# Eight of eleven down-projection chunks of an FFN as seven block products

## The chip, the cores and the metric

The kernel runs on one core of a Trainium2 chip. The metric is the device time of one execution in microseconds (us). The kernel before takes 2031.4 us, the median of three runs (2030.3 to 2031.6).

Engine names follow the profile: PE (TensorE, matrix products), ACT (ScalarE), DVE (VectorE), POOL (GpSimd) and SP (the queue that issues the weight transfers).

## The reference, cut to what matters

```python
def rmsnorm(x, g):
    x32 = x.astype(jnp.float32)
    y = x32 * lax.rsqrt(jnp.mean(x32 * x32, axis=-1, keepdims=True) + EPS)
    return (y * g.astype(jnp.float32)).astype(x.dtype)

def swiglu(x, wg, wu, wd):
    return (jax.nn.silu(x @ wg) * (x @ wu)) @ wd

for i in range(DEPTH):                       # DEPTH = 4
    x = x + 0.5 * rmsnorm(swiglu(rmsnorm(x, g[0]), ffn1_wg[i], ffn1_wu[i], ffn1_wd[i]), g[1])
    ... # the token mixer of the layer: convolution, attention, mLSTM, convolution
    x = x + 0.5 * rmsnorm(swiglu(rmsnorm(x, g[4]), ffn2_wg[i], ffn2_wu[i], ffn2_wd[i]), g[5])
```

x has 256 tokens of 1024 channels, all in float32; the inner width of an FFN, D_FF, is 2816. There are eight FFNs, two in each layer, and four mixers between them.

## The kernel before, in words

**Numbers.** PE multiplies values of a reduced float32 type. Each operand is therefore held as a high part, which is the value rounded to that type, and a low part, which is the rest. One product is three products: high by high, high by low, low by high (`products`, L504 to L508). ACT makes each high part by a copy, DVE makes each low part by a subtraction. For the weights these are `high` (L1103) and `low` (L1494), one of each for every piece.

**Weights.** All weights come from one stream of pieces of 128 x 2048 numbers (1 MB). SP transfers a piece into one of three slots of `raw`; `high` and `low` turn it into one of six slots of `w_high` and `w_low`. A slot of `raw` is given back when `low` of its piece is done (`piece_split`), a slot of `w_high` and `w_low` when the last product with the piece is done (`piece_used`). An FFN takes 33 pieces.

**An FFN.** The inner width is cut into 22 blocks of 128 columns. A block is 48 products of 256 columns: gate and up, 8 slices of channels, three products each. After a block ACT takes silu of the gate half (`silu_of`, L1147), DVE multiplies it by the up half (`times_up`, L1552; done is `h_ready`), and the result, h, is split as well (L1160, L1563; done is `hT_split`). Blocks 0 to 3 are computed the other way round (tokens as rows) and turned by PE afterwards (`transpose_h`, L632); their h is split out of PSUM (L1152, L1558). Blocks use the two PSUM banks 0 and 1 in turn, so that a block waits for the `times_up` of the block before the last one.

The down projection is cut into 11 chunks of 256 rows, two blocks of h each. A chunk (`down_both`) is two token tiles by two halves of 512 output columns by two slices of 128 rows: eight block products, three products each. The last one is cut into two of 256 columns, so a chunk is 21 products of 512 columns and 6 of 256. All chunks add to the four output banks 4 to 7. PE's order is: blocks 0 to 4, chunk 0, block 5, chunk 1, then a loop over units (block, block, chunk) for the chunks 2 to 7, then blocks 18 to 21, and last the chunks 8, 9, 10, output bank by output bank, 66 products up to the point where x is turned for the next sublayer.

**Order.** Each engine works through its own list in the order in which the code is written, and waits on semaphores there. The lists that matter are the functions `ffn` of PE, ACT and DVE, with `unit` in each for the loop.

## Time and profile before

| what | value |
|---|---|
| median of three runs | 2031.4 us (2030.3 to 2031.6) |
| profiled execution, first to last instruction (span) | 2029.3 us |
| what lies around the span, against the median | 2.1 us |
| PE busy | 2020.3 us, 100% of the span |
| DVE busy | 1202.4 us, 59% |
| ACT busy | 965.8 us, 48% |
| weight pieces transferred | 351 of 1 MB and 2 halves |
| mean granted TensorE clock | 0.999 of full speed |

The profile is that of one execution. A row of a timeline has a start in us from the beginning of the span, then the length, the engine, the line of the code, the operation and the tiles that it writes and reads. PE's products overlap each other: the length of a row is that of one product from its first to its last step, and what a product costs in a row of products is the distance between two starts. The table says that PE is busy all the time and the other engines about half of it; how much room they have at a given place is in the timelines, not in these shares.

### The profile page before, as it was taken

To read this page: it belongs to the slowest core of one execution; us is meant where nothing else is said; L and a number is where in the kernel's file an instruction comes from. 1 tells how busy PE (TensorE), PEld (TensorE's weight loads), DVE (VectorE), ACT (ScalarE), POOL (GpSimd) and SP (SyncE) were. 2 spreads that over 40 slices of the span, in tenths; PEclk is the share of its full clock that TensorE was granted. 3 is DMA by queue.
4 is the path that set the end of the run, shared out by engine and by line. 5 is a ranking of instruction groups with operands and counts; after the bars stand their busy time and mean duration, and the time that the engine had idled before them with its cause. 6 is when DMAs were issued, how large, how long until landed. Compare 5 with 4: busy or idle time off the path is not lost.

```text
span 2029.3 us, 36261 instructions
## 1 busy us (share of the span) xinstructions
PE 2020.3 (100%) x15078; PEld 1883.4 (93%) x15078; DVE 1202.4 (59%) x1335; ACT 965.8 (48%) x1176; POOL 26.5 (1%) x52
## 2 busy tenths in 40 slices
PE   9999999999999999999999999999999999999998
PEld 7999989998999999988998999998999999998998
DVE  6446675556545887766456555656456554676453
ACT  6444544444444665665444444645444444545442
POOL 0000000000000000000000000000000000000000
PEclk9999999999999999999999999999999999999999
DMA  8554646455554644436544655634544655555541
GB/s 319 203 193 158 249 153 242 186 187 208 187 191 161 224 171 164 150 126 249 187 186 172 223 187 188 226 138 177 204 186 166 228 189 196 192 196 194 205 186 63
DMA packets 56270, 386.08 MB, mean 190 GB/s; under 512 B 6752, under 2 KB 7136, under 8 KB 11232
## 3 DMA queue, kind: packets, MB, share of 16 engines
q1 hardware_dynamic: 52416, 372.07, 49.7%
q10 hardware_dynamic: 3744, 12.39, 1.9%
q8 instruction: 88, 1.44, 0.3%
q14 instruction: 22, 0.18, 0.0%
HBM read 383.39 MB, written 1.05 MB: 189 GB/s over the span
## 4 chain that ended last, share of the span: by engine, by line
PE 98%; DVE 1%; issue 0%; DMA 0%; ACT 0%; POOL 0%; DVEq 0%; POOLq 0%
PE ps L506 24%; PE ps L508 24%; PE ps L507 24%; PE ps L512 6%; PE ps L514 6%; PE ps L513 6%; PE ps L525 2%; PE ps L528 2%; PE ps L531 2%; PE ps L547 1%; PE ps L863 0%; PE ps L632 0%; PE ps L839 0%; DVE w_low L1494 0%; PE ps L874 0%
## 5 line engine op out<-in xcount | busy, mean ns | idle before, releaser
L1494 DVE TENSOR_TENSOR w_low<-raw,w_high 128x2048 fp32r<-128x2048 f32 x351 | 801.8, 2290 | 312.9 <-ACT w_high L1103 312.8
L1103 ACT ACTIVATE w_high<-raw 128x2048 fp32r<-128x2048 f32 x351 | 668.8, 1911 | 50.9 <-DMA raw<-stream 41.3
L506 PE MATMUL ps<-xT_both,w_high 128*128 128x256 f32 x2304 | 638.0, 277 | 0.0
L507 PE MATMUL ps<-xT_both,w_high 128*128 128x256 f32 x2304 | 637.0, 276 | 0.0
L508 PE MATMUL ps<-xT_both,w_low 128*128 128x256 f32 x2304 | 636.8, 276 | 0.0
L507 PEld LDWEIGHTS ps<-xT_both,w_high 128*128 128x128 f32 x2304 | 433.2, 188 | 0.0
L506 PEld LDWEIGHTS ps<-xT_both,w_high 128*128 128x128 f32 x2304 | 432.7, 188 | 0.0
L508 PEld LDWEIGHTS ps<-xT_both,w_low 128*128 128x128 f32 x2304 | 432.5, 188 | 0.0
L1147 ACT ACTIVATE region<-ps 128x256 f32<-128x256 f32 x176 | 67.4, 383 | 663.0 <-PE ps L508 641.8
L506 PE MATMUL ps<-w_high,oT_hi 128*128 128x512 f32 (+1 forms) x896 | 337.6, 377 | 0.0
L508 PE MATMUL ps<-w_high,oT_lo 128*128 128x512 f32 (+1 forms) x896 | 335.6, 375 | 0.0
L507 PE MATMUL ps<-w_low,oT_hi 128*128 128x512 f32 (+1 forms) x896 | 335.6, 375 | 0.0
L1552 DVE TENSOR_TENSOR region<-region,ps 128x256 f32<-128x256 f32 x176 | 74.0, 421 | 343.1 <-ACT region L1147 342.9
L512 PE MATMUL ps<-xT_both,w_high 128*128 128x256 f32 x736 | 207.3, 282 | 0.0
L514 PE MATMUL ps<-xT_both,w_high 128*128 128x256 f32 x736 | 204.7, 278 | 0.0
L513 PE MATMUL ps<-xT_both,w_low 128*128 128x256 f32 x736 | 204.7, 278 | 0.0
L508 PEld LDWEIGHTS ps<-w_high,oT_lo 128*128 128x128 f32 x896 | 168.4, 188 | 30.6
L506 PEld LDWEIGHTS ps<-w_high,oT_hi 128*128 128x128 f32 x896 | 168.5, 188 | 30.1 <-issue 0.3
L507 PEld LDWEIGHTS ps<-w_low,oT_hi 128*128 128x128 f32 x896 | 168.6, 188 | 29.3
L512 PEld LDWEIGHTS ps<-xT_both,w_high 128*128 128x128 f32 x736 | 138.7, 188 | 0.7
L513 PEld LDWEIGHTS ps<-xT_both,w_low 128*128 128x128 f32 x736 | 138.5, 188 | 0.0
L514 PEld LDWEIGHTS ps<-xT_both,w_high 128*128 128x128 f32 x736 | 138.3, 188 | 0.0
(180 smaller groups left out, 1827.3 us busy)
## 6 DMA issues: line engine op xcount, KB each, us to landing
raw<-stream SPq DMA_DIRECT2D x351, 1024.0 KB, 4.8
gain<-gains ACTq DMA_DIRECT2D x23, 512.0 KB, 5.0
x<-x_in SPq DMA_DIRECT2D x2, 512.0 KB, 4.5
raw<-stream SPq DMA_DIRECT2D x2, 512.0 KB, 6.3
region<-rope_in SPq DMA_DIRECT2D x1, 512.0 KB, 6.1
out<-x SPq DMA_DIRECT2D x1, 512.0 KB, 2.6
att_mask<-att_mask_in SPq DMA_DIRECT2D x1, 320.0 KB, 6.2
out<-x SPq DMA_DIRECT2D x1, 256.0 KB, 2.1
```

Source lines behind the costliest of these rows:

```text
L506: nc.tensor.matmul(acc, lh, rh, start=start, stop=False)
L507: nc.tensor.matmul(acc, lh, rl, start=False, stop=False)
L508: return nc.tensor.matmul(acc, ll, rh, start=False, stop=stop)
L512: nc.tensor.matmul(acc, lh, rh, start=start, stop=False)
L513: nc.tensor.matmul(acc, ll, rh, start=False, stop=False)
L514: return nc.tensor.matmul(acc, lh, rl, start=False, stop=stop)
L525: nc.tensor.matmul(acc, xT_high()[:, k, tok], w_high[:, slot, cols], start=k == 0, stop=False)
L528: nc.tensor.matmul(acc, xT_low()[:, k, tok], w_high[:, slot, cols], start=False, stop=False)
L1103: nc.scalar.activation(w_high[:, p % RING, :], raw[:, p % RAW, :], ACT.Copy).then_inc(piece_high, 1)
L1147: nc.scalar.activation(silu[:, i % 2, :], ps[:, GU_BANK + i % 2, 0:SEQ], ACT.Silu).then_inc(silu_done, 1)
L1494: nc.vector.tensor_tensor(w_low[:, p % RING, :], raw[:, p % RAW, :], w_high[:, p % RING, :], ALU.subtract).then_inc(piece_split, 1)
L1552: nc.vector.tensor_tensor(h[:, i % 2, :], silu[:, i % 2, :], ps[:, GU_BANK + i % 2, SEQ:2 * SEQ], ALU.mult).then_inc(h_ready, 1)
```

## The change

The chunks 0 to 7 of each FFN are computed by Strassen's scheme in the form of Winograd: a chunk is a product of a matrix of h of 2 by 2 blocks (two token tiles, two slices of rows) with one of weights of 2 by 2 blocks (two slices of rows, two halves of columns), and seven block products do instead of eight. The blocks that are multiplied are sums: of h (`sum_h`, three DVE instructions for a chunk) and of weights (`sum_w`, three DVE instructions). Three of the seven products take a weight block as it is (`corner`: its high and low parts are made by `corners_high` and `corners_low`), four take a sum (`sums_high` and `sums_low`). Each of the seven products adds up in a PSUM bank of its own over the eight chunks. After chunk 7 they are put together into the four output banks (`first_part_out` on ACT, `join` with seven instructions on DVE), and the chunks 8, 9 and 10 add to those as before.

As seven banks are taken, blocks 4 to 18 use bank 0 alone, and a block waits for the `times_up` of the block right before it. A unit of PE's loop is now block, three products of the chunk, block, four products of the chunk. The loop runs twice over two units, and two more units are written out behind it. The split of h is made for a whole chunk at once (896 columns) instead of block by block.

```diff
+SEVENS = 8
+SEVEN = ((1, 1, "corner", 0), (6, 3, "corner", 2), (7, 7, "corner", 1), (4, 2, "sum", 3), (5, 5, "sum", 0),
+         (2, 6, "sum", 2), (3, 4, "sum", 1))
+SEVEN_SPLIT = 3
+def gu_bank(i):
+    return GU_BANK + (i % 2 if i < EARLY or i >= BLOCKS - 4 else 0)
...
 # PE
-                def bank_free(i):
-                    if i >= 2:
+                def bank_free(i, turn=0):
+                    if i == BLOCKS - 3:
+                        pe.wait_ge(first_copied, ffn_no(sub) + 1)
+                    elif EARLY < i <= BLOCKS - 4:
+                        pe.wait_ge(h_ready, h0 + i + 4 * turn)
+                    elif i >= 2:
                         pe.wait_ge(h_ready, h0 + i - 1)
...
+                def seven(c, first, last, turn=0):
+                    p = w0 + down_piece(c)
+                    if first == 0:
+                        pe.wait_ge(hT_split, s0 + c + 1 + 2 * turn)
+                        weights_ready(p + RING * turn)
+                    for bank, row, kind, col in SEVEN[first:last]:
+                        if c == 0 and bank == T_BANK + 1:
+                            pe.wait_ge(hT_copied, 2 * ffn_no(sub) + 2)
+                        tok, cols = half_of(c, row, row + 1), slice(col * HALF, (col + 1) * HALF)
+                        if kind == "corner":
+                            rh, rl = corner[:, c % 2, 0, cols], corner[:, c % 2, 1, cols]
+                        else:
+                            rh, rl = w_high[:, p % RING, cols], w_low[:, p % RING, cols]
+                        done = products(ps[:, bank, :], oT_hi_flat[:, tok], oT_lo_flat[:, tok], rh, rl, c == 0,
+                                        c == SEVENS - 1)
+                    if last == len(SEVEN):
+                        done.then_inc(piece_used, 1)
...
-                    block(2 * c + 3, w0 + block_piece(2 * c + 3), turn, 4 * turn)
-                    down_both(c, turn)
+                    seven(c, 0, SEVEN_SPLIT, turn)
+                    block(2 * c + 3, w0 + block_piece(2 * c + 3), turn)
+                    seven(c, SEVEN_SPLIT, len(SEVEN), turn)
...
                             if t == 0 and half == 0:
+                                if c == SEVENS:
+                                    pe.wait_ge(joined, 7 * (ffn_no(sub) + 1))
                                 pe.wait_ge(hT_split, s0 + splits_up_to(FT * c + 1))
...
 # ACT
+            def seven_h_high(sub, c, turn=0):
+                act.wait_ge(h_sum, 3 * (sevens_before(sub) + c + 1 + 2 * turn))
...
+                nc.scalar.activation(oT_hi_flat[:, half_of(c, 1, 8)], h_all[:, c % 2, 1:8, :].rearrange("p a b -> p (a b)"),
                                      ACT.Copy).then_inc(hT_high_done, 1)
+            def corners_high(sub, c, turn=0):
+                p = w_of(sub) + down_piece(c)
+                act.wait_ge(raw_landed[p % RAW], 16 * (p // RAW + 1) + 32 * turn)
...
+                nc.scalar.activation(corner[:, c % 2, 0, :], raw[:, p % RAW, HALF:4 * HALF], ACT.Copy).then_inc(corner_high, 1)
+            def sums_high(sub, c, turn=0):
+                p = w_of(sub) + down_piece(c)
+                act.wait_ge(w_sum, 3 * (sevens_before(sub) + c + 1 + 2 * turn))
+                act.wait_ge(piece_used, p - RING + 1 + RING * turn)
+                nc.scalar.activation(w_high[:, p % RING, :], sums, ACT.Copy).then_inc(piece_high, 1)
...
+            def first_part_out(sub):
+                act.wait_ge(piece_used, free_part(sub, SEVENS - 1))
+                nc.scalar.activation(sums[:, 0:HALF], ps[:, 1, :], ACT.Copy).then_inc(first_copied, 1)
...
 # DVE
+            def sum_h(sub, c, turn=0):
+                n, rows = 3 * (sevens_before(sub) + c + 2 * turn), h_all[:, c % 2, :, :]
...
+                nc.vector.tensor_tensor(rows[:, 4, :], rows[:, 0, :], rows[:, 1, :], ALU.subtract).then_inc(h_sum, 1)
+                dve.wait_ge(h_sum, n + 1)
+                nc.vector.tensor_tensor(rows[:, 5:7, :], rows[:, 0:8:4, :], rows[:, 2:3, :].to_broadcast([P, 2, P]),
+                                        ALU.add).then_inc(h_sum, 1)
+                dve.wait_ge(h_sum, n + 2)
+                nc.vector.tensor_tensor(rows[:, 7, :], rows[:, 3, :], rows[:, 6, :], ALU.subtract).then_inc(h_sum, 1)
+            def seven_h_low(sub, c, turn=0):
+                dve.wait_ge(hT_high_done, H_SPLITS * ffn_no(sub) + c + 1 + 2 * turn)
+                nc.vector.tensor_tensor(oT_lo_flat[:, half_of(c, 1, 8)], h_all[:, c % 2, 1:8, :].rearrange("p a b -> p (a b)"),
+                                        oT_hi_flat[:, half_of(c, 1, 8)], ALU.subtract).then_inc(hT_split, 1)
+            def sum_w(sub, c, turn=0):
...
+                nc.vector.tensor_tensor(to[:, 0:2, :], part[:, BLOCK_B12:BLOCK_B12 + 1, :].to_broadcast([P, 2, HALF]),
+                                        part[:, BLOCK_B11:BLOCK_B22 + 1, :], ALU.subtract).then_inc(w_sum, 1)
+                dve.wait_ge(w_sum, n + 1)
+                nc.vector.tensor_tensor(to[:, 2, :], part[:, BLOCK_B22, :], to[:, 0, :], ALU.subtract).then_inc(w_sum, 1)
+                dve.wait_ge(w_sum, n + 2)
+                nc.vector.tensor_tensor(to[:, 3, :], to[:, 2, :], part[:, BLOCK_B21, :], ALU.subtract).then_inc(w_sum, 1)
+            def corners_low(sub, c, turn=0):
...
+                nc.vector.tensor_tensor(corner[:, c % 2, 1, :], raw[:, p % RAW, HALF:4 * HALF], corner[:, c % 2, 0, :],
+                                        ALU.subtract)
+            def sums_low(sub, c, turn=0):
+                p = w_of(sub) + down_piece(c)
+                dve.wait_ge(piece_high, p + 1 + RING * turn)
+                nc.vector.tensor_tensor(w_low[:, p % RING, :], sums, w_high[:, p % RING, :], ALU.subtract).then_inc(piece_split, 1)
...
+            def join(sub):
+                n = 7 * ffn_no(sub)
+                u = [sums[:, i * HALF:(i + 1) * HALF] for i in range(4)]
+                dve.wait_ge(first_copied, ffn_no(sub) + 1)
+                nc.vector.tensor_tensor(u[1], ps[:, 2, :], u[0], ALU.add).then_inc(joined, 1)
+                nc.vector.tensor_tensor(ps[:, 6, :], ps[:, 6, :], u[0], ALU.add).then_inc(joined, 1)
... # five more of 512 columns; outputs in banks 4 to 7
```

The lists of ACT and DVE are written anew. First, **ACT at the start of the first FFN**, from the copy of piece 4 on. Before:

```order
L1103 ACTIVATE w_high<-raw 128x2048 x2
L1147 ACTIVATE region<-ps 128x256
L1103 ACTIVATE w_high<-raw 128x2048 x2
L1147 ACTIVATE region<-ps 128x256
L1152 ACTIVATE oT_hi<-ps 128x512
L1103 ACTIVATE w_high<-raw 128x2048
```

Now (`xn` holds the sums of the weights, L1217 is `corners_high`, L1224 is `sums_high`, L1207 is `seven_h_high`, L1193 is `silu_of`):

```order
L1149 ACTIVATE w_high<-raw 128x2048
L1217 ACTIVATE corner<-raw 128x1536
L1224 ACTIVATE w_high<-xn 128x2048
L1193 ACTIVATE region<-ps 128x256
L1149 ACTIVATE w_high<-raw 128x2048
L1193 ACTIVATE region<-ps 128x256
L1198 ACTIVATE region<-ps 128x512
L1217 ACTIVATE corner<-raw 128x1536
L1207 ACTIVATE oT_hi<-region 128x896
```

The silu of block 2 (the first L1193 here) stands behind `sums_high` of chunk 0, which waits for DVE.

Second, **DVE at the same place**, before (L1494 is `low`, L1552 `times_up`, L1558 the split of the h of a chunk):

```order
L1494 TENSOR_TENSOR w_low<-raw,w_high 128x2048 x2
L1552 TENSOR_TENSOR region<-region,ps 128x256
L1494 TENSOR_TENSOR w_low<-raw,w_high 128x2048 x2
L1552 TENSOR_TENSOR region<-region,ps 128x256
L1558 TENSOR_TENSOR oT_lo<-ps,oT_hi 128x512
```

Now, from `corners_low` of chunk 0 to the split of its h (L1680 to L1685 are `sum_w`, L1661 to L1666 `sum_h`, L1671 `seven_h_low`, L1691 `corners_low`, L1698 `sums_low`):

```order
L1691 TENSOR_TENSOR corner<-raw,corner 128x1536
L1698 TENSOR_TENSOR w_low<-xn,w_high 128x2048
L1651 TENSOR_TENSOR region<-region,ps 128x256
L1593 TENSOR_TENSOR w_low<-raw,w_high 128x2048
L1651 TENSOR_TENSOR region<-region,ps 128x256
L1661 TENSOR_TENSOR region<-region 128x128
L1663 TENSOR_TENSOR region<-region 128x256
L1666 TENSOR_TENSOR region<-region 128x128
L1680 TENSOR_TENSOR xn<-raw 128x1024
L1683 TENSOR_TENSOR xn<-raw,xn 128x512
L1685 TENSOR_TENSOR xn<-xn,raw 128x512
L1671 TENSOR_TENSOR oT_lo<-region,oT_hi 128x896
```

Ahead of the split of h of chunk 0 now stand the sums of its h and the sums of the weights of chunk 1; ahead of the `times_up` of block 2 stand the sums, the corners and the low parts of chunk 0.

Third, **DVE in one unit of the loop** (two blocks and a chunk), before:

```order
L1552 TENSOR_TENSOR region<-region,ps 128x256
L1493 REGISTER_ALU
L1494 TENSOR_TENSOR w_low<-raw,w_high 128x2048
L1563 TENSOR_TENSOR oT_lo<-region,oT_hi 128x256
L1548 REGISTER_ALU
L1552 TENSOR_TENSOR region<-region,ps 128x256
L1493 REGISTER_ALU
L1494 TENSOR_TENSOR w_low<-raw,w_high 128x2048
L1563 TENSOR_TENSOR oT_lo<-region,oT_hi 128x256
L1493 REGISTER_ALU
L1494 TENSOR_TENSOR w_low<-raw,w_high 128x2048
```

Now (the first of the two units written out behind the loop; in the loop register instructions stand between):

```order
L1651 TENSOR_TENSOR region<-region,ps 128x256
L1593 TENSOR_TENSOR w_low<-raw,w_high 128x2048 x2
L1680 TENSOR_TENSOR xn<-raw 128x1024
L1683 TENSOR_TENSOR xn<-raw,xn 128x512
L1685 TENSOR_TENSOR xn<-xn,raw 128x512
L1651 TENSOR_TENSOR region<-region,ps 128x256
L1661 TENSOR_TENSOR region<-region 128x128
L1663 TENSOR_TENSOR region<-region 128x256
L1666 TENSOR_TENSOR region<-region 128x128
L1691 TENSOR_TENSOR corner<-raw,corner 128x1536
L1671 TENSOR_TENSOR oT_lo<-region,oT_hi 128x896
L1698 TENSOR_TENSOR w_low<-xn,w_high 128x2048
```

Between the two `times_up` of a unit stand five instructions now, behind the second one six, where two and one or two stood before.

## Rows read from the trace of the kernel before

**Rows 1.** The page: span, busy time of the engines, shares of the chain of waits.

```profile
span 2029.3 us, 36261 instructions
...
PE 2020.3 (100%) x15078; PEld 1883.4 (93%) x15078; DVE 1202.4 (59%) x1335; ACT 965.8 (48%) x1176; POOL 26.5 (1%) x52
...
PE 98%; DVE 1%; issue 0%; DMA 0%; ACT 0%; POOL 0%; DVEq 0%; POOLq 0%
```

**Rows 2.** Timeline of PE, second FFN: chunk 7, block 18, last chunks, next turn.

```profile
423.88 0.39 PE L506 MATMUL ps<-w_high,oT_hi 128*128 128x512 f32 x1
...
429.37 0.29 PE L506 MATMUL ps<-xT_both,w_high 128*128 128x256 f32 x1
...
451.14 0.39 PE L506 MATMUL ps<-w_high,oT_hi 128*128 128x512 f32 x1
...
466.12 1.03 PE L547 MATMUL ps<-ident,xn 128*128 128x128 f32 x8
```

**Rows 3.** Groups by line and form: busy us, mean ns | idle before, releaser.

```profile
L1494 DVE TENSOR_TENSOR w_low<-raw,w_high 128x2048 fp32r<-128x2048 f32 x351 | 801.8, 2290 | 312.9 <-ACT w_high L1103 312.8
L1103 ACT ACTIVATE w_high<-raw 128x2048 fp32r<-128x2048 f32 x351 | 668.8, 1911 | 50.9 <-DMA raw<-stream 41.3 <-PE ps L508 6.3 <-PE ps L514 2.6
L1552 DVE TENSOR_TENSOR region<-region,ps 128x256 f32<-128x256 f32 x176 | 74.0, 421 | 343.1 <-ACT region L1147 342.9
L1147 ACT ACTIVATE region<-ps 128x256 f32<-128x256 f32 x176 | 67.4, 383 | 663.0 <-PE ps L508 641.8 <-PE ps L531 20.6
L1160 ACT ACTIVATE oT_hi<-region 128x256 fp32r<-128x256 f32 x144 | 58.3, 405 | 28.7 <-PE ps L508 24.3 <-DVE region L1552 4.4
L1558 DVE TENSOR_TENSOR oT_lo<-ps,oT_hi 128x512 fp32r<-128x512 f32 x16 | 11.0, 688 | 0.5
L1152 ACT ACTIVATE oT_hi<-ps 128x512 fp32r<-128x512 f32 x16 | 9.5, 594 | 0.0
```

**Rows 4.** Timeline of DVE in a head of the mLSTM: two instructions that depend.

```profile
1341.80 0.17 DVE L1886 TENSOR_SCALAR region<-region 128x2 f32<-128x2 f32 x1
1342.00 0.16 DVE L1888 TENSOR_TENSOR region<-region 128x2 f32<-128x2 f32 x1
```

**Rows 5.** Timeline of all engines, second FFN: end of block 5, silu, `times_up`.

```profile
320.10 0.29 PE L506 MATMUL ps<-xT_both,w_high 128*128 128x256 f32 x1
...
325.56 0.39 PE L506 MATMUL ps<-w_high,oT_hi 128*128 128x512 f32 x1
325.76 0.38 ACT L1147 ACTIVATE region<-ps 128x256 f32<-128x256 f32 x1 [3.17 <-PE ps L508]
326.17 0.42 DVE L1552 TENSOR_TENSOR region<-region,ps 128x256 f32<-128x256 f32 x1 [1.26 <-ACT region L1147]
```

**Rows 6.** Busy time of each engine in one unit; columns: stretch, length, engines, clock, DMA share, GB/s.

```profile
363.80:380.20 16.40, 16.40 (x125) 15.57 (x124) 8.31 (x8) 6.79 (x7) 0.00 (x0) 1.00 0.52 192
```

**Rows 7.** DMA issues: the weight pieces; count, KB, median us to landing.

```profile
raw<-stream SPq DMA_DIRECT2D x351, 1024.0 KB, 4.8
```

**Rows 8.** Timeline of DVE and ACT, second FFN, start: `low` of pieces 4, 5; `times_up` 2.

```profile
297.52 3.71 ACT L1103 ACTIVATE w_high<-raw 128x2048 fp32r<-128x2048 f32 x2
299.46 4.49 DVE L1494 TENSOR_TENSOR w_low<-raw,w_high 128x2048 fp32r<-128x2048 f32 x2 [1.38 <-ACT w_high L1103]
303.87 0.41 DVE L1552 TENSOR_TENSOR region<-region,ps 128x256 f32<-128x256 f32 x1
```

**Rows 9.** Timeline of PE, second FFN: h of block 2 turned, block 4, chunk 0.

```profile
308.50 0.38 PE L632 MATMUL ps<-ident,region 128*128 128x128 f32 x2
308.64 0.36 PE L506 MATMUL ps<-xT_both,w_high 128*128 128x256 f32 x1
...
314.38 0.38 PE L632 MATMUL ps<-ident,region 128*128 128x128 f32 x2
314.52 0.47 PE L506 MATMUL ps<-w_high,oT_hi 128*128 128x512 f32 x1
```

**Rows 10.** Timeline of DVE, second FFN, end: the split of h of block 21.

```profile
452.67 0.43 DVE L1563 TENSOR_TENSOR oT_lo<-region,oT_hi 128x256 fp32r<-128x256 f32 x1 [0.48 <-ACT oT_hi L1160]
```

More of the change, by code:

```diff
@@ L686, in ffn @@
                 transpose_h(3)
-                down_both(0)
+                seven(0, 0, len(SEVEN))
                 block(5, w0 + block_piece(5))
-                down_both(1)
-                with pe.Fori(0, (CHUNKS - 5) // 2) as turn:
+                seven(1, 0, len(SEVEN))
+                with pe.Fori(0, (SEVENS - 4) // 2) as turn:
                     unit(2, turn)
                     unit(3, turn)
+                for c in range(SEVENS - 2, SEVENS):
+                    unit(c)
                 for i in range(BLOCKS - 4, BLOCKS):
@@ L1264, in ffn @@
                     load_gains(sub)
[L1265 to L1266 removed]
                 silu_of(sub, 5)
+                corners_high(sub, 2)
+                seven_h_high(sub, 2)
+                sums_high(sub, 2)
                 high(w0 + 11)
[L1269 to L1271 removed]
+                with act.Fori(0, (SEVENS - 4) // 2) as turn:
                     unit(2, turn)
                     unit(3, turn)
[L1274 to L1278 removed]
+                unit(SEVENS - 2)
+                silu_of(sub, BLOCKS - 6)
+                high(w0 + 27)
+                silu_of(sub, BLOCKS - 5)
+                chunk_high(sub, SEVENS)
+                high(w0 + 28)
+                first_part_out(sub)
+                high(w0 + 29)
+                silu_of(sub, BLOCKS - 4)
+                h_high(sub, BLOCKS - 4)
+                high(w0 + 30)
+                high(w0 + 31)
+                silu_of(sub, BLOCKS - 3)
+                h_high(sub, BLOCKS - 3)
+                high(w0 + 32)
+                silu_of(sub, BLOCKS - 2)
+                h_high(sub, BLOCKS - 2)
+                high(w0 + FFN_PIECES)
+                silu_of(sub, BLOCKS - 1)
+                h_high(sub, BLOCKS - 1)
                 high(w0 + FFN_PIECES + 1)
@@ L1638, in ffn, with unit @@
                 w0 = w_of(sub)
-                def unit(c, turn):
+                def unit(c, turn=0):
                     p = w0 + block_piece(2 * c + 2)
                     times_up(sub, 2 * c + 2, turn)
-                    low(p + 5, turn)
-                    h_low(sub, 2 * c + 2, turn)
+                    low(p + 3, turn)
+                    low(p + 4, turn)
+                    sum_w(sub, c + 1, turn)
                     times_up(sub, 2 * c + 3, turn)
-                    low(p + 6, turn)
-                    h_low(sub, 2 * c + 3, turn)
-                    low(p + 7, turn)
+                    sum_h(sub, c + 1, turn)
+                    corners_low(sub, c + 1, turn)
+                    seven_h_low(sub, c + 1, turn)
+                    sums_low(sub, c + 1, turn)
@@ L1650, in ffn @@
                 times_up(sub, 1)
                 low(w0 + 4)
-                low(w0 + 5)
+                sum_w(sub, 0)
+                corners_low(sub, 0)
+                sums_low(sub, 0)
                 times_up(sub, 2)
                 low(w0 + 6)
-                low(w0 + 7)
                 times_up(sub, 3)
-                early_h_low(sub, 0)
+                sum_h(sub, 0)
+                sum_w(sub, 1)
+                seven_h_low(sub, 0)
+                times_up(sub, 4)
+                corners_low(sub, 1)
@@ L1658, in ffn @@
+                sums_low(sub, 1)
+                sum_h(sub, 1)
                 low(w0 + 8)
-                times_up(sub, 4)
-                early_h_low(sub, 1)
+                seven_h_low(sub, 1)
                 low(w0 + 9)
-                h_low(sub, 4)
-                low(w0 + 10)
                 times_up(sub, 5)
-                low(w0 + 11)
-                h_low(sub, 5)
-                low(w0 + 12)
-                with dve.Fori(0, (CHUNKS - 5) // 2) as turn:
+                sum_h(sub, 2)
@@ L1669, in ffn @@
+                sum_w(sub, 2)
+                seven_h_low(sub, 2)
+                corners_low(sub, 2)
+                sums_low(sub, 2)
+                with dve.Fori(0, (SEVENS - 4) // 2) as turn:
                     unit(2, turn)
                     unit(3, turn)
-                for i in range(BLOCKS - 4, BLOCKS):
-                    times_up(sub, i)
-                    if i < BLOCKS - 1:
-                        low(w0 + block_piece(i) + 5)
-                    h_low(sub, i)
+                unit(SEVENS - 2)
@@ new lines, in ffn @@
+                times_up(sub, BLOCKS - 6)
+                low(w0 + 26)
+                low(w0 + 27)
+                times_up(sub, BLOCKS - 5)
+                chunk_low(sub, SEVENS)
+                low(w0 + 28)
+                join(sub)
+                times_up(sub, BLOCKS - 4)
+                low(w0 + 29)
+                h_low(sub, BLOCKS - 4)
+                low(w0 + 30)
+                times_up(sub, BLOCKS - 3)
+                low(w0 + 31)
+                h_low(sub, BLOCKS - 3)
+                low(w0 + 32)
@@ L1676, in ffn @@
+                times_up(sub, BLOCKS - 2)
+                h_low(sub, BLOCKS - 2)
+                low(w0 + FFN_PIECES)
+                times_up(sub, BLOCKS - 1)
+                h_low(sub, BLOCKS - 1)
                 low(w0 + FFN_PIECES + 1)
```

180 lines of the change are left out of this document (102 added, 78 removed).

## Prediction

> **What bounds the kernel now.** I read the busy times first, then the chain of waits: PE is busy over its whole span and holds 98% of the chain [rows 1]. So the time is the length of PE's list, and a change gains only what it takes out of that list, less the holes that it opens. I then read timelines, one engine at a time, at three places of the second FFN: its start, one unit of the loop, its end. What is to be seen in each is how long before PE needs a result it is ready.
>
> **What PE loses.** A chunk before is 27 products; chunk 7 runs from 423.88 to the first product of block 18 at 429.37, 5.49 us [rows 2]. The chunk now is 21 products of 512 columns. The price of one is the distance of two starts in a long row of them: 66 products between 451.14 and 466.12, 14.98 us, are 0.227 us each [rows 2]. So the chunk costs 4.77 us and 0.72 us are saved; with 8 chunks in 8 FFNs that is 64 x 0.72 = 46.1 us. Blocks stay at 48 products, 5.46 us (320.10 to 325.56) [rows 5].
>
> A rule speaks against this size. The row of 66 products says 0.227 us for a product of 512 columns [rows 2]. The Trainium skill (TensorE: Matmul & The Clock Gate, section Back-to-back issue gap) gives about 131 ns per product of 512 columns in a sustained stream of weight loads and products. By that figure 27 products less 21 would give an estimate of 64 x 3 x 0.131 = 25 us in place of some 46, and with the holes below the kernel would stay at its old time. The trace measures this very thing, so I keep its number and give the rule no chance of its own.
>
> **Prices of what is added.** None of this is on PE; it matters where PE waits for it. On DVE, 256 columns take 0.42, 512 take 0.69, 2048 take 2.29 us [rows 3], which is 1.044 ns a column; so 128 take 0.29, 896 take 1.09, 1024 take 1.22, 1536 take 1.75. A following instruction that doesn't depend starts 0.08 before the end (two of 2.29 take 4.49 [rows 8]), one that depends 0.03 after it [rows 4]. On ACT 512 take 0.59 and 2048 take 1.91 [rows 3], so 896 take 0.92 and 1536 1.47; the next starts 0.1 before the end [rows 8]. From one engine to the next I count 0.03 to 0.04 (silu ends 326.14, `times_up` starts 326.17), and silu starts 0.20 after the end of its block [rows 5].
>
> Two forms aren't in the trace. One is the first instruction of `sum_w`, with an operand that is read twice: 1.22 as 1024 plain columns, at least 0.69 as 512, at most 2.29 as 2048 [rows 3]. The other is a DVE instruction that writes PSUM (three of the seven in `join`, 512 columns): 0.69 like the one that reads PSUM, at least 0.42 (256 columns), at most 1.22 (1024 columns by the same slope) [rows 3]. I take 1.22 and 0.69, the rows of the same number of columns.
>
> **The loop.** Times from the start of a unit's first block A. A ends at 5.46, three products of the chunk (9 x 0.227) at 7.50, block B at 12.96, four products at 15.69.
> - silu of A is done at 6.04, `times_up` at 6.49. B, which now needs this very result as there is one bank, wants it at 7.50: 1.0 to spare, where two banks left a block.
> - DVE then does two `low` to 10.9 and the three instructions of `sum_w` (1.22 + 0.69 + 0.69, with gaps) to 13.5. silu of B ends at 13.55, `times_up` at 14.0; wanted by the next block at 15.69: 1.7 to spare.
> - Then `sum_h` (0.29 + 0.42 + 0.29) to 15.1, `corners_low` to 16.75, `seven_h_low` to 17.8, `sums_low` to 20.0. ACT's part (`sums_high` 13.5 to 15.4, `seven_h_high` to 16.2) is ahead of that. The next chunk starts at 15.69 + 5.46 = 21.15: 1.1 to spare.
> - DVE is free from 20.0 to the next `times_up` at 21.8. It works 14.0 of 15.7 us, where it was 8.31 of 16.40 [rows 6]; ACT 8.9.
> - Transfers: the chunk's slot of `raw` comes free at 20.0, that is 4.3 into the next unit, and 4.8 us later [rows 7], at 9.1, the next chunk is there; `sum_w` wants it at 10.9.
> So the loop gets through without a hole; the number of pieces and SP's list are unchanged.
>
> **The start of each FFN** (times of the second one). Before, `low` of pieces 4 and 5 ended at 303.95 and `times_up` of block 2 followed at once, 303.87 to 304.28; PE wanted it at 308.50, when it turns h [rows 8, 9]. Now `low` of piece 4 ends at 301.75, `sum_w` at 304.33, `corners_low` at 306.0; `sums_high` runs on ACT from 304.37 to 306.28, `sums_low` to 308.6, and only then `times_up` of block 2, to 308.95. silu of block 2 has waited behind `sums_high` as well. PE waits 0.5 us.
> Behind it, without a gap: `low` of piece 6 to 311.15, `times_up` 3 to 311.5, `sum_h` to 312.5, `sum_w` of chunk 1 to 315.05, `seven_h_low` of chunk 0 to 316.06. PE wants that 6.02 us after it turned h of block 2 (308.50 to 314.52 [rows 9]), at 315.05: it waits 1.05.
> DVE goes on: it waits for silu of block 4, which stands behind `sums_high` of chunk 1 on ACT (to 317.0), does `times_up` 4 to 317.74, then `corners_low` 1, `sums_low` 1, `sum_h` 1, `low` 8, `seven_h_low` 1 (325.8; PE wants it at 326.4), `low` 9, `times_up` 5 (328.35), `sum_h` 2, `sum_w` 2, `seven_h_low` 2, `corners_low` 2, `sums_low` 2 to 336.9. PE has then done chunk 0 (316.1 to 320.9), block 5, chunk 1, block 6 and wants chunk 2 at 336.6: 0.35. Sum 1.9 us.
>
> **The end of each FFN** (from the start of block 16). `low` of piece 28 ends at 18.8; `join` follows, seven instructions at 0.60 to 0.69, to 23.0. PE wants `join` only at 37.5, behind blocks 18 to 21. But `times_up` of block 18, due at 21.8, stands behind `join` and ends at 23.4, and the rest is moved with it: `low` 29 to 25.6, which frees the slot for piece 32; that lands 4.8 later at 30.4, its high part is there at 32.3, `low` 32 at 34.6; `times_up` 20 at 35.0, `high` 33 on ACT 35.3 to 37.2, `low` 33 to 39.6, `times_up` 21 to 39.9, `h_high` to 40.35, `h_low` to 40.8. PE wants that behind 12 products, at 37.53 + 2.73 = 40.26: 0.55 us. Before, `h_low` was done at 453.10 and wanted at 451.14 + 2.73 = 453.87, 0.77 to spare [rows 2, 10]. The rest of the joint between two sublayers moves along.
>
> **The sum.** Each restart after a hole costs some 0.1 (the first product behind transposes is 0.08 longer than the usual 0.39 [rows 2, 9]); with four holes an FFN loses 1.9 + 0.55 + 0.4 = 2.85 us, eight lose 22.8. The profiled execution spans 2029.3 and lies 2.1 us below the median of the runs: 2029.3 + 2.1 - 46.1 + 22.8 = 2008.1 us. Bounds: `sum_w` stands three times ahead of the last hole of the start, so each 0.1 us on its first instruction is worth up to 0.3 us an FFN. At 2.29 the three add 3.2 us, 26 in all, to 2034; at 0.69 they take away 1.6, or 13 in all, to 1995. PSUM writes at 1.22 add 1.6 to the end, 13 in all; at 0.42 they take 0.55, 4 in all.
>
> **Rivals.**
> - No holes: about 2031.4 - 46.1 = 1985. For it: DVE and ACT wait for each other and for PE in the rows, and each of my holes is a margin of 0.35 to 1.05 us over some 15 us of DVE work. Against: at the start DVE's instructions stand end to end from 301.7 to 316.1. Chance 0.12.
> - The loop is bound by DVE. The chain from the end of B to `sums_low` takes 7.05 us and has 8.2. If it takes over 8.2, each 0.1 us beyond costs 6 units x 8 = 48 times that, 4.8 us. From 0.49 beyond (a chain of 8.7, 23% over mine) the remaining 23.3 us are gone. For it: 14.0 of 15.7 us is little room, and register instructions stand between. Against: the durations spread little and the loop before had such instructions too. Chance 0.14, half of it without a gain: 2015 to 2045.
> - Slower products. Block 4, right behind transposes and a wait, took 5.74 us (308.64 to 314.38) where block 5 took 5.46 [rows 5, 9]. If the 14 blocks per FFN that now wait for the one before them all ran so, 14 x 8 x 0.28 = 31 us would be added: 2039, slower than before. It decides from 11 of the 14 blocks on (23.3 / 8 / 0.28). For it: the wait is new, and 1 us ahead of need instead of a block. Against: blocks behind a chunk of 512 columns run at 5.46 in the loop, and here each stands behind one. Chance 0.07.
> - `join` comes too late because its PSUM writes are far beyond my bound: above some 3 us each it would hold the last chunks. Chance 0.03; 2020 to 2035.
> - The change doing other than it says, in the number of products, I exclude: the lists show 21 products in a chunk.
>
> **How the numbers follow.** My forecast, holes at both ends of each FFN and none in the loop, has 0.64 and gives 2008, by itself 1996 to 2022. About 0.2% of the time, 4 us, is what can be told from no change. Faster: 0.64 + 0.12 + half of 0.14 + part of the late `join`, 0.84. Within 4 us: 0.05. Slower: slower products and the rest of the loop's case, 0.11. The range of 1988 to 2034 takes in the bounds of the two unknown forms and the milder half of the loop's case, reaches towards the no-hole case, and leaves some 0.2 outside.
>
> **What would show it.** In the profile after, PE's busy time should fall by 46 us against the span, and the share of PE in the chain below 98%, with DVE in its place. The starts of blocks in the loop should lie 7.50 and 8.19 us apart. Holes of PE should stand ahead of the transposes of h of block 2, of chunk 0, of chunk 2, and behind 12 products of the last chunks, each of the size above. DVE should be busy 14.0 us in a unit. I am wrong if a unit takes over 15.8 us, if a block takes over 5.5, or if the holes at the start sum to under 1 or over 4 us.

## The result: 4.6 us faster where 23 were forecast

The kernel before ran in 2031.38 us (median of nine runs), the changed one in 2026.83; the ratio is 0.9979, with a 95% interval of 0.9969 to 0.9988. The forecast was 2008.1. The sign is right, the size is a fifth of what was forecast.

The page of the changed kernel, span, busy times and shares of the chain of waits; these are the lines that answer to [rows 1]:

```profile
span 2024.4 us, 35859 instructions
...
PE 2005.5 (99%) x14694; PEld 1864.8 (92%) x14694; DVE 1573.7 (78%) x1783; ACT 1093.8 (54%) x1208; POOL 26.6 (1%) x52
...
PE 91%; DVE 6%; ACT 2%; issue 1%; DMA 1%; SPq 0%; POOL 0%; DVEq 0%; POOLq 0%; ACTq 0%
```

384 products are gone, as they should, but PE's busy time fell by 14.8 us and not by 46. PE still reads 99% busy, and that number cannot say why. The Trainium skill (Perfetto Trace Analysis, section Identifying the Most-Contended Engine) warns that TensorE's busy share is no good measure of how near a kernel is to its limit; both traces agree, since 99 to 100% covers a loss of 27 us here.

The timeline of PE in the second FFN of the changed kernel: block, three products, block, four products, block; then block 18 and the first of the last chunks (start, duration, line):

```profile
379.16 0.28 PE L551 MATMUL ps<-xT_both,w_high 128*128 128x256 f32 x1
...
384.81 0.39 PE L551 MATMUL ps<-corner,oT_hi 128*128 128x512 f32 x1
...
386.85 0.28 PE L551 MATMUL ps<-xT_both,w_high 128*128 128x256 f32 x1
...
392.50 0.39 PE L551 MATMUL ps<-w_high,oT_hi 128*128 128x512 f32 x1
...
395.22 0.28 PE L551 MATMUL ps<-xT_both,w_high 128*128 128x256 f32 x1
...
427.36 0.28 PE L551 MATMUL ps<-xT_both,w_high 128*128 128x256 f32 x1
...
449.97 0.39 PE L551 MATMUL ps<-w_high,oT_hi 128*128 128x512 f32 x1
```

The groups of three and four products take 2.04 and 2.72 us, 4.76 together, against 5.49 for a chunk in [rows 2]: the saving is there. But each block takes 5.65 us (379.16 to 384.81), where it took 5.46 [rows 5], and the four blocks in a row take 22.61 where they took 21.77 (429.37 to 451.14 [rows 2]). These four have no chunk between them and no wait that ended late; still all 192 products are slower, by 4%.

Two groups of instructions, of the kernel before and of the changed one, show the same over all FFNs (count | busy us, mean ns | idle before). Before:

```profile
L506 PE MATMUL ps<-xT_both,w_high 128*128 128x256 f32 x2304 | 638.0, 277 | 0.0
```

After:

```profile
L551 PE MATMUL ps<-xT_both,w_high 128*128 128x256 f32 x2304 | 647.8, 281 | 0.0
```

Four nanoseconds in the mean look like nothing, but products overlap: what counts is the distance of two starts, 5.46 / 48 = 0.1137 us before and 5.65 / 48 = 0.1178 after.

For the whole execution I summed these distances by kind of product. A distance over 0.30 us counts as one product, and the rest of it as a hole:

| kernel | chunks, us | blocks (6912 products), us | other products, us | holes, us | all, us |
|---|---|---|---|---|---|
| before | 569.5 | 786.8 | 654.7 | 11.4 | 2022.4 |
| after | 523.3 | 814.0 | 656.3 | 23.8 | 2017.4 |
| difference | -46.2 | +27.2 | +1.6 | +12.4 | -5.0 |

The blocks gave back 27.2 of the 46.2 us, and holes and the rest 14. So the question is what slowed the blocks.

### The profile page after: what moved, and what is told of

It reads as the page before. It is cut to its first block, busy times and chain, and to the rows that moved or that the text cites. A ratio compares the mean times of both kernels' runs of the same rounds, so it can differ in the third digit from the quotient of the medians.

```text
span 2024.4 us, 35859 instructions
## 1 busy us (share of the span) xinstructions
PE 2005.5 (99%) x14694; PEld 1864.8 (92%) x14694; DVE 1573.7 (78%) x1783; ACT 1093.8 (54%) x1208; POOL 26.6 (1%) x52
## 4 chain that ended last, share of the span: by engine, by line
PE 91%; DVE 6%; ACT 2%; issue 1%; DMA 1%; SPq 0%; POOL 0%; DVEq 0%; POOLq 0%; ACTq 0%
PE ps L551 22%; PE ps L553 22%; PE ps L552 22%; PE ps L557 6%; PE ps L559 6%; PE ps L558 6%; DVE w_low L1593 2%; PE ps L573 1%; PE ps L576 1%; PE ps L570 1%; PE ps L592 1%; DVE xn L1680 1%; DVE w_low L1698 1%; ACT w_high L1149 1%; ACT w_high L1224 1%
## 5 line engine op out<-in xcount | busy, mean ns | idle before, releaser
L1593 DVE TENSOR_TENSOR w_low<-raw,w_high 128x2048 fp32r<-128x2048 f32 x287 | 651.4, 2288 | 133.8 <-ACT w_high L1149 133.7
L551 PE MATMUL ps<-xT_both,w_high 128*128 128x256 f32 x2304 | 647.8, 281 | 0.0
L553 PE MATMUL ps<-xT_both,w_low 128*128 128x256 f32 x2304 | 647.2, 281 | 0.0
L552 PE MATMUL ps<-xT_both,w_high 128*128 128x256 f32 x2304 | 647.2, 281 | 0.0
L1149 ACT ACTIVATE w_high<-raw 128x2048 fp32r<-128x2048 f32 x287 | 546.5, 1911 | 44.2 <-DMA raw<-stream 34.6
L1193 ACT ACTIVATE region<-ps 128x256 f32<-128x256 f32 x176 | 67.3, 383 | 365.5 <-PE ps L553 356.9
L551 PE MATMUL ps<-w_high,oT_hi 128*128 128x512 f32 x576 | 226.3, 393 | 0.0
L553 PE MATMUL ps<-w_high,oT_lo 128*128 128x512 f32 x576 | 224.4, 390 | 0.0
L552 PE MATMUL ps<-w_low,oT_hi 128*128 128x512 f32 x576 | 224.3, 389 | 0.0
L557 PE MATMUL ps<-xT_both,w_high 128*128 128x256 f32 x736 | 207.2, 282 | 0.0
L558 PE MATMUL ps<-xT_both,w_low 128*128 128x256 f32 x736 | 204.7, 278 | 0.0
L559 PE MATMUL ps<-xT_both,w_high 128*128 128x256 f32 x736 | 204.7, 278 | 0.0
L1224 ACT ACTIVATE w_high<-xn 128x2048 fp32r<-128x2048 f32 x64 | 122.7, 1917 | 53.9 <-DVE xn L1685 53.9
L1698 DVE TENSOR_TENSOR w_low<-xn,w_high 128x2048 fp32r<-128x2048 f32 x64 | 146.4, 2287 | 2.5 <-ACT w_high L1224 2.5
L553 PEld LDWEIGHTS ps<-w_high,oT_lo 128*128 128x128 f32 x576 | 108.1, 188 | 22.7
```

The costliest lines, as they stand in the source:

```text
L551: nc.tensor.matmul(acc, lh, rh, start=start, stop=False, skip_group_check=goes_on)
L552: nc.tensor.matmul(acc, lh, rl, start=False, stop=False, skip_group_check=goes_on)
L553: return nc.tensor.matmul(acc, ll, rh, start=False, stop=stop, skip_group_check=goes_on)
L557: nc.tensor.matmul(acc, lh, rh, start=start, stop=False)
L558: nc.tensor.matmul(acc, ll, rh, start=False, stop=False)
L559: return nc.tensor.matmul(acc, lh, rl, start=False, stop=stop)
```

## The experiments

Three theories. **Kick**: before, a chunk ended in six products of 256 columns, as `down` cut its very last product in two; the change dropped that cut, so each block is now entered straight from products of 512 columns, and its products then stay at the wider distance (the forecasts call the distance of two starts the pitch). **Wait**: with one bank, a block waits for a result that is ready 0.9 us ahead, and PE's queue gets too little lead. **Load**: VectorE is busy 13.65 of 16.06 us in a unit and hampers PE's reads.

The times of e1, e2, m3, e5, e6 and e7 are medians of four executions, those of the others come from one execution each. The sums by kind of product are always those of the profiled execution.

**e1: the cut put back into the changed kernel**, at the end of every group (chunks 1 to 7):

```diff
+                        if c and bank == SEVEN[last - 1][0]:
+                            for part in range(2):
+                                some = slice(part * 256, part * 256 + 256)
+                                done = products(ps[:, bank, some], oT_hi_flat[:, tok], oT_lo_flat[:, tok],
+                                                rh[:, some], rl[:, some], False, ...)
+                            continue
```

> The changed kernel, with the last product of every group of seven (chunks 1 to 7) that a block follows cut into two of 256 columns, as the kernel before had it at a chunk's end. Kick theory (blocks entered straight from products of 512 columns keep the pitch of 0.1178 us, those entered by way of 256-column products the one of 0.1133): blocks 6 to 21 take 5.45 us where they took 5.65, 16 x 0.20 x 8 = 26 us less; the 13 cuts per FFN cost 13 x 8 x 0.04 = 4 us and some holes come back (chunk 2 and end, up to 6 us): about 2010 us, 2004 to 2014. Wait theory (the one-bank wait ends only 0.9 us ahead of a block, and the sequencer's small lead is what slows the products) and load theory (VectorE at 85% busy slows the reads of SBUF): blocks stay at 5.65, time 2027 to 2031.

Measured: 2019.62 us, ratio 0.9932 (0.9916 to 0.9949). Blocks 6 to 21 go to 5.46, block 5, which stands behind the uncut chunk 0, stays at 5.65; together they sum to 788.7 us, 25.3 less than after, as the kick theory has it; the cuts cost 4.9 us, as priced. The miss is in the holes, 41.0 us for 23.8, in a profiled execution that was the slowest of the four (2014.76 to 2023.90). The waits of PE in e1 (engine, line waited for: us, times, longest):

```profile
PE ps L551 <- DVE oT_lo L1730: 9.3, 7, 3.2
PE ps L551 <- DVE oT_lo L1677: 7.3, 8, 1.0
PE ps L683 <- DVE region L1657: 4.4, 9, 1.6
```

The first is new: it is the hole at an FFN's end, which the slow blocks had covered. Its place in the second FFN of e1, on PE and DVE:

```profile
448.50 2.29 DVE L1599 TENSOR_TENSOR w_low<-raw,w_high 128x2048 fp32r<-128x2048 f32 x1 [1.38 <-ACT w_high L1155]
450.71 0.41 DVE L1657 TENSOR_TENSOR region<-region,ps 128x256 f32<-128x256 f32 x1
451.61 0.43 DVE L1730 TENSOR_TENSOR oT_lo<-region,oT_hi 128x256 fp32r<-128x256 f32 x1 [0.48 <-ACT oT_hi L1247]
...
449.73 0.39 PE L553 MATMUL ps<-w_high,oT_lo 128*128 128x512 f32 x1
452.09 0.50 PE L551 MATMUL ps<-w_high,oT_hi 128*128 128x512 f32 x1 [1.98 <-DVE oT_lo L1730]
```

The last `times_up` stands behind a `w_low` of the next sublayer, and behind 12 products PE's next one starts 2.4 us later, where 0.23 is usual. Not all of the 41.0 us is waiting. In two of the seven places, behind waits of 3.23 and 1.93 us, the granted clock fell to 0.50 (the level of 1.2 GHz), and 23 products lay up to 0.43 us apart, some 4.5 us more; the wait of 1.98 us above brought no such fall. The longer one (columns as in [rows 6]):

```profile
635.70:642.00 6.30, 6.26 (x15) 4.91 (x16) 4.94 (x4) 3.70 (x4) 0.00 (x0) 0.50 0.62 215
```

**e2: the cut taken out of the kernel before**, nothing else:

```diff
-                            if t == 1 and half == 1 and j == FT - 1:
-                                for part in range(2):
-                                    ...
-                                continue
```

> The kernel before, with the cut of a chunk's last product into two of 256 columns taken out; nothing else of the change. Kick theory: blocks 5 to 21 of each FFN go from 5.45 to 5.65 us, 17 x 0.20 x 8 = 27 us more, less 64 x 0.04 = 3 us for the cut: about 2055 us. Wait theory and load theory: neither the waits nor VectorE's work are changed, blocks stay at 5.45, time 2028 to 2031.

Measured: 2056.21 us, 24.5 more than before (ratio 1.0122, 1.0105 to 1.0139); blocks sum to 814.6 us (+27.8), chunks to 566.4 (-3.1), holes stay at 11.5. Its group reads as that of after:

```profile
L506 PE MATMUL ps<-xT_both,w_high 128*128 128x256 f32 x2304 | 648.2, 281 | 0.0
```

VectorE's work (1202.1 us busy for 1202.4) and, within 0.4 us, PE's waits are those of the kernel before. Wait and load theory gave 2028 to 2031 and cannot make this: the cut alone carries the 27 us.

**e3: fewer columns in the weight sums** (16 for 512 and 1024, so the products use stale numbers):

```diff
-                nc.vector.tensor_tensor(to[:, 2, :], part[:, BLOCK_B22, :], to[:, 0, :], ALU.subtract)...
+                nc.vector.tensor_tensor(to[:, 2, 0:16], part[:, BLOCK_B22, 0:16], to[:, 0, 0:16], ALU.subtract)...
```

> The changed kernel, with the three sums of weight blocks per chunk cut to 16 columns each (so the sums' products use stale numbers): VectorE loses about 3 of its 13.7 busy us per unit of 16.06. Load theory: blocks 5.45 to 5.55 us, time about 2000 to 2012. Kick theory and wait theory: blocks stay at 5.65; only holes at an FFN's start shrink, time 2012 to 2027.

Measured: 2012.59 us. VectorE's busy time fell to 1444.2 us, and the blocks did not move (814.0 us, 281 ns). What fell are the holes, to 11.0, the value of before. The waits of PE in after:

```profile
PE ps L551 <- DVE oT_lo L1671: 7.7, 8, 1.5
PE ps L683 <- DVE region L1651: 2.8, 8, 0.4
```

In e3 the first of these lines is gone, and of the second one wait of 0.4 us is left, as in the kernel before. So the load theory falls (e2 had slow blocks with VectorE at 59%, too), and the 12 us of added holes go with the weight sums, which stand ahead of h's work at an FFN's start.

**e4: the cut only behind the first three products** of each seven (`and last == SEVEN_SPLIT` added to e1's condition).

> The changed kernel with the cut of e1 only at the end of the first three of the seven products (chunks 2 to 7), that is ahead of blocks 7, 9, 11, 13, 15 and 17 alone. Kick theory: within one loop these blocks take 5.45 us and those behind the last four products (8, 10, 12, ...) stay at 5.65; 6 x 0.20 x 8 = 10 us less, 2 us for the cuts: about 2019 us. Load theory and wait theory: both kinds stay at 5.65, time 2027 to 2030.

Measured: 2021.98 us. The starts of PE, second FFN:

```profile
385.32 0.28 PE L551 MATMUL ps<-corner,oT_hi 128*128 128x256 f32 x1
...
386.04 0.29 PE L551 MATMUL ps<-xT_both,w_high 128*128 128x256 f32 x1
...
391.49 0.39 PE L551 MATMUL ps<-w_high,oT_hi 128*128 128x512 f32 x1
...
394.23 0.28 PE L551 MATMUL ps<-xT_both,w_high 128*128 128x256 f32 x1
...
399.88 0.39 PE L551 MATMUL ps<-corner,oT_hi 128*128 128x512 f32 x1
```

Within one loop, the block behind six products of 256 columns takes 5.45 us (386.04 to 391.49), the next one, behind products of 512, 5.65 (394.23 to 399.88), and so on in turn up to block 17. Each entry into a block decides it anew.

**m2: the same cut in the first product of a group** (`SEVEN[first]` for `SEVEN[last - 1]`).

> The changed kernel with the same cut into six products of 256 columns, the same count of instructions and the same waits as e1, but in the first product of each group instead of the last, so that products of 512 columns stand between it and the block. Kick theory: blocks stay at 5.65 us and the cuts cost 13 x 8 x 0.04 = 4 us: 2028 to 2032. If it is the count of instructions or a longer lead of the queue that speeds the blocks: 5.46, time as e1, 2014 to 2020.

Measured: 2033.74 us; blocks 814.4 us. With as many instructions as e1 and the same waits, but products of 512 columns between the cut and the block, nothing is won and the cut is paid (chunks 529.3); the time is 2 us above the kick theory's range.

**m1 and m3: two products of 256 columns in place of six**; only the third of the last product's matmuls is cut:

```diff
+                        if c and bank == SEVEN[last - 1][0]:
+                            nc.tensor.matmul(ps[:, bank, :], oT_hi_flat[:, tok], rh, ...)
+                            nc.tensor.matmul(ps[:, bank, :], oT_hi_flat[:, tok], rl, ...)
+                            for part in range(2):
+                                some = slice(part * 256, part * 256 + 256)
+                                done = nc.tensor.matmul(ps[:, bank, some], oT_lo_flat[:, tok], rh[:, some], ...)
+                            continue
```

> The changed kernel, with only the third of the three matmuls of a group's last product cut in two of 256 columns (so two products of 256 columns stand ahead of a block instead of e1's six). If two are enough to bring a block to its quicker pitch: blocks 6 to 21 take 5.46 us, time as e1, 2014 to 2020. If the quick pitch has to be found within several 256-column products before the block's first wait: blocks stay at 5.65, 2026 to 2029.

> The kernel of m1 once more (two products of 256 columns ahead of each block, nothing else), timed in rounds: kick theory: the one profile of m1 had blocks 6 to 21 at the quick pitch and 2011.7 us; 2010 to 2015 us. Against the kernel before the change (2031.6) that is what the change is worth when its blocks keep their pitch; the load and wait theories have no room for it (2026 to 2029).

Measured: 2011.73 us (m1, under its range of 2014 to 2020) and 2013.05 (m3), ratio 0.9914 (0.9896 to 0.9932). Two are nearly always enough: the blocks of m3 sum to 789.3 us, the cuts cost 2.3 us for e1's 4.9. Of the 128 blocks 6 to 21 of m3, three stay at 5.65, each of them a block 7; in m1 five of the eight blocks 7 do. With six narrow products (e1) none did. Why block 7 is the exception is not shown. In the profiled execution of m3, which took 2011.03 us:

| kernel | chunks, us | blocks, us | other, us | holes, us |
|---|---|---|---|---|
| m3 less before | -43.9 | +2.5 | +1.0 | +19.6 |

**m4: a block's waits taken ahead of the last three products** of the group (`bank_free` and `weights_ready` called in `seven`, not in `block`).

> The changed kernel without any cut; the two waits of a block (for its bank and for its weights) are taken ahead of the last three products of 512 columns instead of ahead of the block's first product, so that the step from 512 to 256 columns carries no wait. Rival form of the wait theory (it is a wait at that very step that slows the block): blocks 6 to 18 take 5.46 us, about 2003 to 2014. Kick theory (it is the step in width itself): blocks stay at 5.65 us, 2025 to 2029.

Measured: 2026.55 us, blocks 812.9. Second FFN:

```profile
354.95 0.28 PE L551 MATMUL ps<-xT_both,w_high 128*128 128x256 f32 x1
...
360.42 0.39 PE L551 MATMUL ps<-w_high,oT_hi 128*128 128x512 f32 x1
...
379.16 0.28 PE L551 MATMUL ps<-xT_both,w_high 128*128 128x256 f32 x1
...
384.82 0.39 PE L551 MATMUL ps<-corner,oT_hi 128*128 128x512 f32 x1
```

With no wait at the step in width most blocks stay at 5.65 (379.16), so it isn't the wait that slows them. But two of the sixteen blocks 6 to 21 of this FFN, as the one at 354.95, ran at 5.45 to 5.47 with no narrow product ahead; over all eight FFNs it is five of 128. What set these five is not settled.

**m5: the third matmul cut into 384 and 128 columns** instead of 256 and 256.

> As m1, but the third matmul of a group's last product is cut into 384 and 128 columns instead of twice 256. If anything narrower than 512 columns ahead of a block brings its quick pitch: blocks 6 to 21 at 5.46 us, 2010 to 2016. If it must be products of the block's own width: blocks stay at 5.65, 2026 to 2030.

Measured: 2016.66 us, just above the first range. A block takes 5.51 us:

```profile
376.82 0.33 PE L551 MATMUL ps<-xT_both,w_high 128*128 128x256 f32 x1
...
382.34 0.39 PE L551 MATMUL ps<-corner,oT_hi 128*128 128x512 f32 x1
```

Its products run 0.113 apart behind the first ones, so the narrower products need not have the block's width.

**e5, e6, e7: the holes.** e5 is e1 with h of the last block ahead of the next sublayer's first piece:

```diff
                 h_low(sub, BLOCKS - 2)
-                low(w0 + FFN_PIECES)
                 times_up(sub, BLOCKS - 1)
                 h_low(sub, BLOCKS - 1)
+                low(w0 + FFN_PIECES)
                 low(w0 + FFN_PIECES + 1)
```

(ScalarE's list in the same way.)

> e1 with one more edit: at an FFN's end ScalarE and VectorE take the last block's h (silu, product, high and low part) ahead of the next sublayer's first piece of weights instead of behind it. In e1 the last products waited 2.4 us for the low part of the last h, which ended at 451.6 + 0.4 us behind a low part of weights of 2.3 us; here it should end near 449.2, before the products at 449.9 want it. Kick theory with the wait read rightly: blocks at 5.46 as in e1, the 2.4 us hole goes to under 0.4, 8 x 2.0 to 2.3 = 16 to 18 us less than e1: about 2003 us, 2000 to 2008. If the wait at the end is really for the join or for the weights (rival reading), the hole stays and the time is e1's, 2015 to 2020.

Measured: 2016.20 us, 13 above the forecast. The hole behind 12 products is gone, but the pieces that were put back now stand ahead of the norm, and PE waits there:

```profile
PE ps L592 <- DVE xn L1634: 7.6, 7, 1.5
```

e6 is e5 with the start put in another order as well, ScalarE's list to match, and chunk 0's last product cut too:

```diff
                 sum_w(sub, 0)
+                times_up(sub, 2)
                 corners_low(sub, 0)
                 sums_low(sub, 0)
-                times_up(sub, 2)
                 ...
                 sum_h(sub, 0)
+                seven_h_low(sub, 0)
                 sum_w(sub, 1)
-                seven_h_low(sub, 0)
```

> e5 with the start of an FFN ordered anew too and chunk 0's last product also cut: the product with up of block 2 ahead of the low part of chunk 0's sums, the low part of chunk 0's h ahead of the weight sums of chunk 1, silu of block 4 and the copy of h ahead of chunk 1's high part. Two holes of an FFN's start (0.5 us ahead of the transposes of h, 1.1 ahead of chunk 0) should go, and block 5 take 5.46 for 5.65: 8 x 1.6 + 8 x 0.17 = 14 us less than e5: about 1989 us, 1986 to 1996. If VectorE's sum of work at the start is what counts and not its order, the holes come back behind it (chunk 2, block 5): 1996 to 2003.

Measured: 2012.12 us, ratio 0.9903 (0.9886 to 0.9919). The two holes went and came back ahead of chunks 1 and 2:

```profile
PE ps L551 <- DVE w_low L1704: 4.4, 8, 0.6
PE ps L551 <- DVE oT_lo L1677: 3.8, 8, 0.5
```

So the holes moved and did not go, as the rival has it: VectorE's sum of work there, not its order. The time lies above both ranges, since they were reckoned from e5's forecast; against e5 as measured 4 us were won, where order alone was to give 14 and the rival 0 to 7. e7 takes work out of that stretch. It has the end order of e5 but not e6's order at the start. Its main edit, on VectorE (`joint_part` of the sublayer, run ahead of `ffn`):

```diff
                 if before_ffn(joint):
                     times_up(joint, 0)
+                    low(w0 + 4)
                 xT(joint, 1)
```

Beside this, `sum_w` of chunk 1 is done in two goes around `seven_h_low` of chunk 0, `seven_h_low` of chunk 1 comes ahead of `low` of piece 8, the next sublayer's third piece is split behind the norm, and m1's cut, in all eight chunks, replaces e1's. ScalarE's list is made to match.

> The cut of m1 in all eight chunks, the end order of e5, and the piece order mended where e6 still waited: the fourth piece of an FFN is split into high and low ahead of the transposes (VectorE idles 2.5 us there), chunk 1's h goes ahead of the low part of piece 8, one weight sum of chunk 1 fills VectorE's 1.0 us of idling, and the third piece of the next sublayer is split behind the first half's norm instead of ahead of it. In e6 the waits per FFN were 0.65 ahead of chunk 1, 0.72 ahead of chunk 2 and 1.1 ahead of the next sublayer's transposes. If order is what these waits hang on: 8 x 1.37 + 7 x 1.1 = 19 us less than e6's 2012, and 13 x 8 x 0.027 = 3 us less for four fewer products of 256 columns at each cut: about 1991 us, 1988 to 2000. If VectorE's sum of work decides them: they come back one chunk later, 2004 to 2012.

Measured: 2003.01 us, ratio 0.9854 (0.9837 to 0.9872), the best of all: 29 us below the kernel before, timed beside it (2032.17). It is 12 above its forecast, between the two ranges, so it doesn't decide between order and sum of work; the edits were not timed one by one. The waits left are few and uneven:

```profile
PE ps L551 <- DVE w_low L1709: 5.0, 4, 2.4
PE ps L592 <- DVE xn L1636: 3.2, 4, 1.0
```

## Why the prediction was wrong, step by step

- **The chunks' saving, 46.1 us**: 46.2 measured, by the distance of starts that the prediction took from [rows 2]. The figure of the Trainium skill that was weighed against it (TensorE: Matmul & The Clock Gate, section Back-to-back issue gap, some 131 ns for a product of 512 columns) does not hold for these products: 0.227 us again.
- **"Blocks stay at 48 products, 5.46 us"**: this is the step that failed. It took from [rows 5] a duration that hung on what ran ahead of the block. The diff removes the `for part in range(2)` in `down`, so the row's neighbour was about to change; the prediction counted those products (27 in a chunk) but gave them no effect on the blocks behind them. Blocks 5 to 21 took 5.65: 17 x 8 x 0.20 = 27 us, the 27.2 of the table, in a term that the sum had at nothing. e2 shows the same loss in the kernel before, without the rest of the change.
- **The rival "slower products"** named the symptom, with a chance of 0.07, and the wrong cause: the new wait (m4, m2 and e2 speak against it). Its argument against, that blocks behind a chunk of 512 columns run at 5.46, was false, since in the rows of before they stood behind six products of 256. Its price, 0.28 us from block 4 [rows 9], was near the 0.20 found, and held for more blocks than it supposed. That price was itself the wider distance: 42 products of block 4 in the kernel before take 4.94 us, 0.1176 each.

```profile
309.08 0.28 PE L506 MATMUL ps<-xT_both,w_high 128*128 128x256 f32 x1
...
314.02 0.28 PE L506 MATMUL ps<-xT_both,w_high 128*128 128x256 f32 x1
```

  So both distances stood in the trace of before, and the rival took the wider one for the price of a wait.
- **The holes, 22.8 us**: 12.4 measured. 0.5 us ahead of the transposes of block 2 and 1.1 ahead of chunk 0 came as worked out:

```profile
307.80 0.39 PE L553 MATMUL ps<-w_high,xT_both 128*128 128x512 f32 x1
308.53 0.44 PE L683 MATMUL ps<-ident,region 128*128 128x128 f32 x2 [0.35 <-DVE region L1651]
...
314.29 0.38 PE L683 MATMUL ps<-ident,region 128*128 128x128 f32 x2
315.64 0.50 PE L551 MATMUL ps<-corner,oT_hi 128*128 128x512 f32 x1 [0.97 <-DVE oT_lo L1671]
```

  The holes ahead of chunk 2 (0.35) and at the end (0.55) were absent or 0.1. With quick blocks (m3) the one at the end is there, 0.6 to 1.6 us, so the slower blocks had covered it and 0.55 was too small; the one ahead of chunk 2 stays under 0.1 even then. The holes of m3 add 19.6, and the time is 2013, 5 above the forecast. So the miss of 27 us was softened by 10 us of holes that did not come, about half of them because the blocks were slow: that the change still came out faster is luck and no merit of the sum.
- **The loop without holes**: right. It has none; the unit is 16.06 us for 15.69 only by two blocks of 0.2, and VectorE works 13.65 us where 14.0 were reckoned (length, then PE, PEld, DVE, ACT, POOL, granted clock, DMA share, GB/s; the answer to [rows 6]):

```profile
379.16:395.22 16.06, 16.06 (x118) 15.25 (x117) 13.65 (x14) 8.62 (x8) 0.00 (x0) 1.00 0.52 196
```

- **What would show it**: the limits of 15.8 us for a unit and 5.5 for a block were set and exceeded, at 16.06 and 5.65, and the second names the failing step.

## What to carry to other kernels

A duration read from a trace belongs to the instruction and to what ran ahead of it: when a diff changes the neighbour, as by removing a cut that looks like an oddity, ask what the neighbour did for the row you carry over. Sum PE's time by the distance of starts, kind by kind, and never by its busy share; a small table of four terms found here what the page hid. And once the bound engine gets quicker, expect its suppliers to be late in places where they had just been in time: of the 25 us won back in m3, 7 went to new holes, and e5 and e6 mostly moved such holes by order; the best time came with e7, where work was taken out of the crowded stretch as well.

## What the runs showed of the hardware that was not expected

Products of 256 columns with a weight load each ran at two distances, 0.1133 (5.44 / 48, blocks 19 to 21 before) and 0.1178 us, at the same granted clock of 1.00 (the level of 2.4 GHz), and, behind the first few products, kept one of them for as long as they followed each other, 192 products in the longest row. Coming straight from products of 512 columns they kept the wider one, but for five blocks of m4; with six products of 256 columns between the narrower, and so with 384 and 128, and with two of 256 but for some blocks 7. Products of 512 columns are not the only way to the wider one: block 4, which follows transposes of 128 columns, ran at it in seven of eight FFNs before and in four of eight after the change. The formula of the Trainium skill for an isolated product (TensorE: Matmul & The Clock Gate, section Back-to-back issue gap), columns divided by 2.4 plus about 2.5 ns, would make 109 ns an estimate for 256 columns; the narrower distance is 4% above it, the wider 8%. In the timeline of starts the weight load lay 0.110 us ahead of its product in quick blocks and 0.114 in slow ones. Why the way of entry fixes this is left open: the runs show what brings it about in nearly all blocks, not what it is inside the engine.
